# Sharing the low-half subtraction of a hybrid encoder kernel between VectorE and GpSimd

## The chip, the core and the metric

The kernel runs on one core of a Trainium2 chip. The metric is the device time of one execution in microseconds, as the median of several runs. A core has a matmul engine (TensorE, PE in the rows, its weight loads PEld), VectorE (DVE), ScalarE (ACT), GpSimd (POOL) and SyncE (SP), whose queue issues most DMAs. Each engine executes its own instructions in order and waits on semaphores for the others.

## The reference

Two layers on 256 tokens of width 1024. Each adds a mixer and a feed-forward part to the residual `h`. Cut to its core:

```python
xn = rms_norm(h, norm_mix_g[l])
proj = xn @ w_in + b_in                      # 1024 x 6144
q, k, v, u_f, u_x, u_g, gates = split(proj)
y_a = neighbourhood_attention(q, k, v, rpb)  # 8 heads, 4 x 16 window, bias
y_b = fourier_mix(u_f)                       # real part of a 2-D DFT
y_c = recurrent_branch(u_x, u_g, ...)        # conv, two RG-LRU scans, GeLU gate
y_br = einsum('bskc,kcd->bskd', stack(y_a, y_b, y_c), w_branch)
h += sum(sigmoid(gates) * y_br) @ w_out
xn = rms_norm(h, norm_ffn_g[l])
h += swiglu(xn)                              # layer 0: dense, width 3072
h += moe_swiglu(xn)                          # layer 1: top 2 of 8 experts, width 1536
out = rms_norm(h, final_g)
```

## The kernel before, in words

All weights are fp32 and stream from HBM once, in 496 **units** of 128 partitions x 1024 columns (512 KB each): 68 for mixer 0, 72 for the dense layer, 68 for mixer 1 and 36 for each of 8 experts. Constants `BASE_MIX`, `BASE_FF` and `BASE_MOE` (208) number them through.

A unit passes through four engines. SyncE's queue (`load`, L282) fetches it into a slot of a ring, 6 slots of the tile `raw` before the experts, 18 in them (6 of `raw` and 12 in `mix`, which the mixers no longer need). It may refill a slot when the unit that was there has been split, told by the semaphore `lo_done`. ScalarE (`hi`, L448) rounds it to the matmul's reduced format: `w_hi`. It waits for the data and for `unit_used` of the unit four before, since `w_hi` and `w_lo` have 4 slots (`RH`). VectorE (`lo`, L754) waits for `hi_done` and makes the rest, `w_lo = raw - w_hi`, in one instruction on 1024 columns. TensorE (`split`, L1249) waits for `lo_done` and does every product in three passes: hi by hi, hi by lo, lo by hi (`mm3`). In the mixers and the dense layer a unit is mostly 24 matmuls of 256 columns, in the experts 6 of 512. ScalarE and VectorE prepare units three ahead (`AHEAD`) of the one that TensorE is at.

The order of all other work is written out by hand between the units: in each stage's loop over `k`, VectorE does its `lo` and then what the index calls for (`AT_F1`, `AT_CONV`, `AT_LF`, `AT_ATT` and so on: Fourier copies, convolution, gates and scans, attention's score addition, maximum and normalisation). In the experts' loop (`turn`, one turn an expert) VectorE also does the product of the SwiGLU halves, the low half of its transpose, copies for the gathered rows, the one-hot matrix `g_t`, and the additions of the scattered rows to `h`; nearly all of these read PSUM (tile `ps`) with at most one operand in SBUF, while `w_lo` has both in SBUF.

GpSimd has little to do: it issues the loads of the row vector `row` (`load_row`, L406), adds the window's mask to the attention bias table in four instructions a mixer (`mask_tables`, L412), as soon as a pair of heads has landed (`bias_in[hp]`), and once subtracts the first half of `yl`.

Of the kernel before, what the change touches and what calls it, by code (L numbers as in the profile page):

```python
# [39 lines left out]
RAW_MOE = 18  # L40
RH = 4

AHEAD = RH - 1


# [16 lines left out]

AT_F1, AT_F2, AT_LF, AT_LB, AT_GELU, AT_ATT = 8, 12, 16, 25, 34, 28
AT_CONV = 9

UNITS_ATT = [(hp, t) for hp in range(HEADS // 2) for t in range(TT)]
NA = len(UNITS_ATT)
# [36 lines left out]
def build(nc, x, norm_mix_g, w_in, b_in, rpb, conv_w, conv_b, lru_wa, lru_ba, lru_wx, lru_bx,  # L104
# [12 lines left out]
    with ExitStack() as ctx:  # L117
# [95 lines left out]

        raw_full = [sem(f"raw_full{i}") for i in range(RAW)]
        mix_full = [sem(f"mix_full{i}") for i in range(RAW_MOE - RAW)]
        hi_done, lo_done, unit_used = sem("hi_done"), sem("lo_done"), sem("unit_used")

        ident_in, const_in, vec_in, rw_in = sem("ident_in"), sem("const_in"), sem("vec_in"), sem("rw_in")
        x_in = [sem(f"x_in{t}") for t in range(TT)]
        bias_in = [sem(f"bias_in{hp}") for hp in range(HEADS // 2)]  # L220
        wlru_in, row_in = sem("wlru_in"), sem("row_in")
        vec_t, col_ok, lam_act, col2_ok, zeroed = sem("vec_t"), sem("col_ok"), sem("lam_act"), sem("col2_ok"), sem("zeroed")
        eps_ok, bias_ok = sem("eps_ok"), sem("bias_ok")

# [56 lines left out]
        def _(sp):  # L281
            def load(base, k, src, i=0, per=0):  # L282

                u = base + k
                ring = RAW_MOE if u >= BASE_MOE else RAW
                dst, arrived, _ = place(u)
                if u >= ring:
                    sp.wait_ge(lo_done, i * per + (u - ring + 1))
                sp.dma_start(dst.rearrange("p (k n) -> p k n", k=src.shape[1]), src).then_inc(arrived, 16)

            def square(w, r, c):
# [5 lines left out]
            def load_tables(l, k):  # L297

                if 0 <= k < 4:
                    g, hh = k // 2, k % 2  # L300
                    w = (lru_wa, lru_wx)[g]
                    for d in range(2):
                        sp.dma_start(wlru[hh * HD:(hh + 1) * HD, d, g, :, :],
                                     w[l, d, hh::2, :, :].rearrange("m c o -> c m o")).then_inc(wlru_in, 16)
                elif 4 <= k < 4 + HEADS:

                    hd = k - 4
                    for r in range(2):
                        src = bass.AP(rpb.tensor, ((l * HEADS + hd) * (2 * KH_MAX - 1) + KH_MAX - ROWS + 1 - r) * P,
                                      [[1, GRID_W], [P, BT_SLOTS], [1, GRID_W]])  # L310
                        sp.dma_start(bias_t[r * GRID_W:(r + 1) * GRID_W, hd * BT_SLOTS:(hd + 1) * BT_SLOTS, :],
                                     src).then_inc(bias_in[hd // 2], 16)

            def load_vectors():

# [52 lines left out]
            def experts(p):  # L368
                base = BASE_MOE + p * E * U_EX
                if p == 0:  # L370

                    sp.wait_ge(lo_done, BASE_MOE)
                with sp.Fori(0, E) as e:
                    k = 0
                    gu, dn = moe_w_gu[0, e], moe_w_down[0, e]
                    for what, s in (("gu", 0), ("gu", 1), ("dn", 0), ("gu", 2), ("dn", 1), ("dn", 2)):
                        if what == "gu":
                            for c in (s, FE_STEPS + s):
                                for r in range(4):
                                    load(base, k, square(gu, r, c), e, U_EX)  # L380
                                    k += 1
                        else:
                            for r in range(4):
                                load(base, k, wide(dn, 4 * s + r), e, U_EX)
                                k += 1
# [17 lines left out]

        @block.gpsimd
        def _(pool):
            def load_row(src, offset, read=None, count=0):  # L406

                if read is not None:
# [3 lines left out]
            def mask_tables(l, hp):  # L412

                pool.wait_ge(const_in, 16)
                pool.wait_ge(bias_in[hp], 16 * 4 * (l + 1))
                n = 2 * BT_SLOTS
                m = cst[:, C_MASK:C_MASK + GRID_W].unsqueeze(1).to_broadcast([P, n, GRID_W])
                pool.tensor_tensor(bias_t[:, n * hp:n * hp + n, :], bias_t[:, n * hp:n * hp + n, :], m,
                                   ALU.add).then_inc(bias_ok, 1)

            def mixer(l):
                load_row(b_in, l * IN_COLS + 2 * BR, normed, 2 * TT * (2 * l + 1))
                for hp in range(HEADS // 2):
                    mask_tables(l, hp)
                load_row(norm_ffn_g, l * D, evac_d, evacs(DVE_EVACS, l, GROUPS.index(V)))

            load_row(norm_mix_g, 0)
            pool.memset(ux_t[:, :, :], 0.0).then_inc(zeroed, 1)
            mixer(0)
            load_row(norm_mix_g, D, normed, 2 * TT * 2)  # L430
            mixer(1)
            load_row(final_g, 0, normed, 2 * TT * 4)

            pool.wait_ge(hnh_ok, 1)
            pool.tensor_tensor(ylf[:, 0:D], gflat[:, 0:D], yhf[:, 0:D].bitcast(F32),
                               ALU.subtract).then_inc(hnl_pool, 1)


        @block.scalar
# [305 lines left out]
        def _(dve):  # L745
# [8 lines left out]
            def lo(base, k, i=0, per=0):  # L754

                u = base + k
                dve.wait_ge(hi_done, i * per + (u + 1))
                dve.tensor_tensor(w_lo[:, u % RH, :], place(u)[0],  # L758
                                  w_hi[:, u % RH, :].bitcast(F32), ALU.subtract).then_inc(lo_done, 1)

            def norm(n):
                for t in range(TT):
# [477 lines left out]
        def _(pe):  # L1240
# [7 lines left out]

            def split(base, k, i=0, per=0):  # L1249
                u = base + k  # L1250
                pe.wait_ge(lo_done, i * per + (u + 1))
                return w_hi[:, u % RH, :], w_lo[:, u % RH, :]

            def unit_columns(base, k, r, banks, xs, width, i=0, per=0, last=None):
# [378 lines left out]
```

## Time and profile before

| | |
|---|---|
| median of 3 runs | 1180.34 us (1177.63 to 1181.73) |
| profiled execution: its time, its span | 1180.34 us, 1178.5 us |
| PE, DVE, ACT, POOL busy | 1133.8, 879.0, 721.2, 23.8 us |
| mean granted clock of TensorE | 0.991 of full speed |
| HBM read | 269.84 MB |

Busy time of PE counts matmuls whose ends are modelled and which overlap; the distance between two starts tells more than a duration. An engine's busy time over the whole span says little here, since the four stages are bound differently, so stretches are read one by one. A row of a timeline that ends in x2 or x3 is several instructions merged: its length runs from the first one's start to the last one's end. Where two engines' rows have the same time, their starts and ends can be compared directly.

### The profile page before, as it was taken

What the parts mean: (1) busy time and instruction counts of PE and PEld (TensorE: products, weight loads), DVE (VectorE), ACT (ScalarE), POOL (GpSimd) and SP (SyncE); (2) the same over time, 40 slices, a digit from 0 to 9 for tenths busy, and PEclk for the clock granted to TensorE, in tenths of its full rate; (3) what the DMA queues carried; (4) which work ended last, traced back from release to release, by engine and by line L of the source; (5) the groups of instructions that cost most, each with busy time, mean ns of one, the idle gap of its engine ahead of it and who ended that gap; (6) DMA issues with size and microseconds to landing.
All of it is one profiled execution on the core that took longest, in us unless ns stands there. A gap on an engine that the chain in (4) does not pass through costs nothing.

```text
span 1178.5 us, 19502 instructions
## 1 busy us (share of the span) xinstructions
PE 1133.8 (96%) x7004; PEld 994.2 (84%) x7004; DVE 879.0 (75%) x1049; ACT 721.2 (61%) x941; POOL 23.8 (2%) x21
## 2 busy tenths in 40 slices
PE   7989999989999998999999989999999999999995
PEld 6979889979999997989889958888888888888883
DVE  4956885854544466666885869999999999999985
ACT  4447764445444345357764457777777878777774
POOL 0300000000000000200000000000000000000000
PEclk9989999999999999999999999999999999999998
DMA  9945445555655667745445398999999999999940
GB/s 280 255 138 180 125 143 179 168 172 181 192 169 165 204 199 190 209 152 179 126 144 178 109 339 298 342 323 347 331 333 337 327 337 322 350 318 352 325 165 38
DMA packets 137897, 271.70 MB, mean 231 GB/s; under 512 B 26424, under 2 KB 26736, under 8 KB 137840
## 3 DMA queue, kind: packets, MB, share of 16 engines
q1 hardware_dynamic: 136832, 267.26, 69.5%
q0 software_dynamic: 1008, 3.67, 1.0%
q8 instruction: 37, 0.61, 0.2%
q14 instruction: 20, 0.16, 0.0%
HBM read 269.84 MB, written 1.05 MB: 230 GB/s over the span
## 4 chain that ended last, share of the span: by engine, by line
PE 85%; DVE 9%; ACT 3%; issue 2%; DMA 1%; DVEq 0%; ACTq 0%; POOLq 0%
PE ps L1245 26%; PE ps L1247 25%; PE ps L1246 25%; DVE w_lo L758 4%; DVE h L1124 2%; PE ps L1358 1%; ACT w_hi L456 1%; PE ps L1306 1%; PE ps L1491 1%; PE ps L1492 1%; PE ps L1471 1%; DMA row<-in_norm_mix_g_dram 1%; PE ps L1470 1%; PE ps L1386 1%; PE ps L1397 1%
## 5 line engine op out<-in xcount | busy, mean ns | idle before, releaser
L758 DVE TENSOR_TENSOR w_lo<-raw,w_hi 128x1024 fp32r<-128x1024 f32 x304 | 372.5, 1239 | 198.8 <-ACT w_hi L456 193.8
L456 ACT ACTIVATE w_hi<-raw 128x1024 fp32r<-128x1024 f32 x304 | 317.8, 1058 | 256.4 <-PE ps L1247 244.4
L1245 PE MATMUL ps<-xh,w_hi 128*128 128x256 f32 x1024 | 292.8, 286 | 0.1
L1247 PE MATMUL ps<-xh,w_lo 128*128 128x256 f32 x1024 | 290.1, 283 | 0.0
L1246 PE MATMUL ps<-xl,w_hi 128*128 128x256 f32 x1024 | 290.1, 283 | 0.0
L758 DVE TENSOR_TENSOR w_lo<-mix,w_hi 128x1024 fp32r<-128x1024 f32 x192 | 230.7, 1222 | 29.1 <-ACT w_hi L456 24.0
L456 ACT ACTIVATE w_hi<-mix 128x1024 fp32r<-128x1024 f32 x192 | 203.7, 1061 | 72.1 <-PE ps L1247 72.0
L1245 PE MATMUL ps<-w_hi,xh 128*128 128x512 f32 x512 | 203.7, 398 | 0.8 <-issue 0.2
L1247 PE MATMUL ps<-w_hi,xl 128*128 128x512 f32 x512 | 199.9, 390 | 0.0
L1246 PE MATMUL ps<-w_lo,xh 128*128 128x512 f32 x512 | 199.7, 390 | 0.0
L1245 PEld LDWEIGHTS ps<-xh,w_hi 128*128 128x128 f32 x1024 | 196.7, 192 | 3.0 <-issue 2.1
L1246 PEld LDWEIGHTS ps<-xl,w_hi 128*128 128x128 f32 x1024 | 196.7, 192 | 0.3
L1247 PEld LDWEIGHTS ps<-xh,w_lo 128*128 128x128 f32 x1024 | 196.5, 192 | 0.0
L1245 PEld LDWEIGHTS ps<-w_hi,xh 128*128 128x128 f32 x512 | 96.3, 188 | 26.3 <-DVE w_lo L758 5.9
L1245 PE MATMUL ps<-w_hi,yh 128*128 128x512 f32 x288 | 115.4, 401 | 0.8 <-DVE yl L1100 0.2
L1247 PEld LDWEIGHTS ps<-w_hi,xl 128*128 128x128 f32 x512 | 96.2, 188 | 20.7
L1247 PE MATMUL ps<-w_hi,yl 128*128 128x512 f32 x288 | 112.6, 391 | 0.0
L1246 PE MATMUL ps<-w_lo,yh 128*128 128x512 f32 x288 | 112.4, 390 | 0.0
L1246 PEld LDWEIGHTS ps<-w_lo,xh 128*128 128x128 f32 x512 | 96.5, 188 | 18.8
L1245 PEld LDWEIGHTS ps<-w_hi,yh 128*128 128x128 f32 x288 | 54.2, 188 | 14.2 <-issue 4.1
L1247 PEld LDWEIGHTS ps<-w_hi,yl 128*128 128x128 f32 x288 | 54.1, 188 | 11.7
L1246 PEld LDWEIGHTS ps<-w_lo,yh 128*128 128x128 f32 x288 | 54.2, 188 | 10.1
(202 smaller groups left out, 1121.8 us busy)
## 6 DMA issues: line engine op xcount, KB each, us to landing
mix<-in_moe_w_gu_dram SPq DMA_DIRECT2D x112, 512.0 KB, 5.3
raw<-in_w_in_dram SPq DMA_DIRECT2D x96, 512.0 KB, 4.1
raw<-in_moe_w_gu_dram SPq DMA_DIRECT2D x80, 512.0 KB, 5.7
mix<-in_moe_w_down_dram SPq DMA_DIRECT2D x80, 512.0 KB, 4.6
raw<-in_ffn_w_gu_dram SPq DMA_DIRECT2D x48, 512.0 KB, 3.9
raw<-in_w_branch_dram SPq DMA_DIRECT2D x24, 512.0 KB, 3.4
raw<-in_ffn_w_down_dram SPq DMA_DIRECT2D x24, 512.0 KB, 4.9
raw<-in_w_out_dram SPq DMA_DIRECT2D x16, 512.0 KB, 3.4
```

The source lines that it names most:

```text
L456: act.activation(w_hi[:, u % RH, :], src, ACT.Copy).then_inc(hi_done, 1)
L758: dve.tensor_tensor(w_lo[:, u % RH, :], place(u)[0], w_hi[:, u % RH, :].bitcast(F32), ALU.subtract).then_inc(lo_done, 1)
L1124: dve.tensor_tensor(h[:, t, 512 * half:512 * half + 512], ps[:, (6, 7, 4, 5)[q], :], h[:, t, 512 * half:512 * half + 512], ALU.add).then_i ...
L1245: mm(dst, ah, bh, start=first, stop=False, skip_group_check=True)
L1246: mm(dst, ah, bl, start=False, stop=False, skip_group_check=True)
L1247: return mm(dst, al, bh, start=False, stop=last, skip_group_check=True)
L1306: ins = pe.transpose(ps[:, 4 + c // 2, at:at + P], hn[:, t, P * c:P * c + P], ident)
L1358: ins = mm(ps[q, 4 + 2 * g + m // 2, SEQ * (m % 2):SEQ * (m % 2) + SEQ], wlru[q, d, g, m, :], conv_t[q, m, :], start=True, stop=True)
L1386: ins = mm(ps[HD * hh:HD * hh + HD, 6, P * t:P * t + P], v_t[:, kt, HD * hd:HD * hd + HD], pt_t[:, hh, P * kt:P * kt + P], start=(kt == 0) ...
L1397: ins = pe.transpose(ps[:, 7, at:at + P], p_t[:, j % 2, hh, P * kt:P * kt + P], ident)
L1470: mm(ps[:, 6 + half, :], g_t[:, t, :], yhf[:, o:o + 512], start=(t == 0), stop=False)
L1471: ins = mm(ps[:, 6 + half, :], g_t[:, t, :], ylf[:, o:o + 512], start=False, stop=(t == TT - 1))
```

## The change

The subtraction is cut by columns. VectorE does columns 0 to `cut`, GpSimd columns `cut` to 1024, with `cut` 512 before the experts and 704 in them. Semaphore `lo_done` becomes `lo_dve` and `lo_pool`, and TensorE and the loads wait for both. GpSimd gets loops that go through all units, with its other work set between them: the `b_in` row at unit 3, mask additions at units 14, 16, 18 and 20, the `norm_ffn_g` row at 28. The four semaphores `bias_in[hp]` become one.

```diff
+CUT, CUT_MOE = 512, 704
...
+AT_MASK = (14, 16, 18, 20)
...
                 if u >= ring:
-                    sp.wait_ge(lo_done, i * per + (u - ring + 1))
+                    sp.wait_ge(lo_dve, i * per + (u - ring + 1))
+                    sp.wait_ge(lo_pool, i * per + (u - ring + 1))
...
         def _(pool):
+            def lo(base, k, i=0, per=0):
+
+                u = base + k
+                cut = CUT_MOE if base >= BASE_MOE else CUT
+                pool.wait_ge(hi_done, i * per + (u + 1))
+                pool.tensor_tensor(w_lo[:, u % RH, cut:], place(u)[0][:, cut:],
+                                   w_hi[:, u % RH, cut:].bitcast(F32), ALU.subtract).then_inc(lo_pool, 1)
...
-                pool.wait_ge(bias_in[hp], 16 * 4 * (l + 1))
+                pool.wait_ge(bias_in, 16 * 2 * (HEADS * l + 2 * hp + 2))
...
             def mixer(l):
-                load_row(b_in, l * IN_COLS + 2 * BR, normed, 2 * TT * (2 * l + 1))
-                for hp in range(HEADS // 2):
-                    mask_tables(l, hp)
-                load_row(norm_ffn_g, l * D, evac_d, evacs(DVE_EVACS, l, GROUPS.index(V)))
+                for k in range(U_MIX):
+                    if k == 3:
+
+                        load_row(b_in, l * IN_COLS + 2 * BR, normed, 2 * TT * (2 * l + 1))
+                    if k in AT_MASK:
+                        mask_tables(l, AT_MASK.index(k))
+                    if k == 28:
+                        load_row(norm_ffn_g, l * D, evac_d, evacs(DVE_EVACS, l, GROUPS.index(V)))
+                    lo(BASE_MIX[l], k)
+
+            def dense():
+                for k in range(8):
+                    lo(BASE_FF, k)
+                load_row(norm_mix_g, D, normed, 2 * TT * 2)
+                with pool.Fori(0, FF_STEPS - 1) as i:
+                    for k in range(12):
+                        lo(BASE_FF + 8, k, i, 12)
+                for k in range(4):
+                    lo(BASE_FF + U_FF - 4, k)
+
+            def experts(p):
+                with pool.Fori(0, E) as e:
+                    for k in range(U_EX):
+                        lo(BASE_MOE + p * E * U_EX, k, e, U_EX)
...
             def lo(base, k, i=0, per=0):
 
                 u = base + k
+                cut = CUT_MOE if base >= BASE_MOE else CUT
                 dve.wait_ge(hi_done, i * per + (u + 1))
-                dve.tensor_tensor(w_lo[:, u % RH, :], place(u)[0],
-                                  w_hi[:, u % RH, :].bitcast(F32), ALU.subtract).then_inc(lo_done, 1)
+                dve.tensor_tensor(w_lo[:, u % RH, 0:cut], place(u)[0][:, 0:cut],
+                                  w_hi[:, u % RH, 0:cut].bitcast(F32), ALU.subtract).then_inc(lo_dve, 1)
...
             def split(base, k, i=0, per=0):
                 u = base + k
-                pe.wait_ge(lo_done, i * per + (u + 1))
+                pe.wait_ge(lo_dve, i * per + (u + 1))
+                pe.wait_ge(lo_pool, i * per + (u + 1))
```

On GpSimd's queue, at the start of mixer 0, stood before:

```order
L410 DMA row<-in_b_in_dram 128x1024 [waits normed]
L418 ISA
L418 TENSOR_TENSOR mix<-mix,cst 128x768 [waits bias_in0,const_in]
L418 TENSOR_TENSOR mix<-mix,cst 128x768 [waits bias_in1,const_in]
L418 TENSOR_TENSOR mix<-mix,cst 128x768 [waits bias_in2,const_in]
L418 TENSOR_TENSOR mix<-mix,cst 128x768 [waits bias_in3,const_in]
L410 DMA row<-in_norm_ffn_g_dram 128x1024 [waits evac_d]
```

and stands now:

```order
L414 TENSOR_TENSOR w_lo<-raw,w_hi 128x512 [waits hi_done] x3
L421 DMA row<-in_b_in_dram 128x1024 [waits normed]
L414 TENSOR_TENSOR w_lo<-raw,w_hi 128x512 [waits hi_done] x11
L429 TENSOR_TENSOR mix<-mix,cst 128x768 [waits bias_in,const_in]
L414 TENSOR_TENSOR w_lo<-raw,w_hi 128x512 [waits hi_done] x2
L429 TENSOR_TENSOR mix<-mix,cst 128x768 [waits bias_in,const_in]
```

The `b_in` load is behind three halves of `w_lo`, and 11 more stand between it and the first mask addition (two between each of the next). In the second place, GpSimd's queue from the last mask addition of mixer 1 before:

```order
L418 TENSOR_TENSOR mix<-mix,cst 128x768 [waits bias_in3,const_in]
L410 DMA row<-in_norm_ffn_g_dram 128x1024 [waits evac_d]
L410 DMA row<-in_final_g_dram 128x1024 [waits normed]
L435 TENSOR_TENSOR yl<-gates,yh 128x1024 [waits hnh_ok]
```

and, from the end of mixer 1 to the first halves of the experts' loop, now:

```order
L414 TENSOR_TENSOR w_lo<-raw,w_hi 128x512 [waits hi_done] x40
L421 DMA row<-in_final_g_dram 128x1024 [waits normed]
L466 TENSOR_TENSOR yl<-gates,yh 128x1024 [waits hnh_ok]
L454 UNCONDITIONAL_BRANCH
L454 ISA
L414 TENSOR_TENSOR w_lo<-raw,w_hi 128x320 [waits hi_done]
L413 REGISTER_ALU
L414 TENSOR_TENSOR w_lo<-raw,w_hi 128x320 [waits hi_done]
```

The subtraction into `yl` is followed by the experts' loop, whose 36 halves a turn have 320 columns. In the third place, the middle of a turn on VectorE (units 12 to 14; `h` is the addition of scattered rows, `REGISTER_ALU` computes a wait's value), stood before:

```order
L1124 TENSOR_TENSOR h<-ps,h 128x512 [waits sc_ps]
L757 REGISTER_ALU
L758 TENSOR_TENSOR w_lo<-mix,w_hi 128x1024 [waits hi_done]
L1123 REGISTER_ALU
L1124 TENSOR_TENSOR h<-ps,h 128x512 [waits sc_ps]
L1123 REGISTER_ALU
L1124 TENSOR_TENSOR h<-ps,h 128x512 [waits sc_ps]
L757 REGISTER_ALU
L758 TENSOR_TENSOR w_lo<-mix,w_hi 128x1024 [waits hi_done]
L1100 TENSOR_TENSOR yl<-ps,yh 128x512 [waits ah_ok]
```

and stands now:

```order
L1161 TENSOR_TENSOR h<-ps,h 128x512 [waits sc_ps]
L794 REGISTER_ALU
L795 TENSOR_TENSOR w_lo<-mix,w_hi 128x704 [waits hi_done]
L1160 REGISTER_ALU
L1161 TENSOR_TENSOR h<-ps,h 128x512 [waits sc_ps]
L1160 REGISTER_ALU
L1161 TENSOR_TENSOR h<-ps,h 128x512 [waits sc_ps]
L794 REGISTER_ALU
L795 TENSOR_TENSOR w_lo<-mix,w_hi 128x704 [waits hi_done]
L1137 TENSOR_TENSOR yl<-ps,yh 128x512 [waits ah_ok]
```

Nothing is moved there; the instructions on `w_lo` have 704 columns instead of 1024.

## Rows read from the trace of the kernel before

**Rows 1.** The page, part 1: busy time, share of the span, instructions.

```profile
PE 1133.8 (96%) x7004; PEld 994.2 (84%) x7004; DVE 879.0 (75%) x1049; ACT 721.2 (61%) x941; POOL 23.8 (2%) x21
```

**Rows 2.** Source line 1577, one group a turn: min/median/max ns, first and last start.

```profile
L1577 PE MATMUL ps<-cst,g_t x16: 270/272/274, 733.3 to 1130.1; 128*128 128x128 f32 x16
```

**Rows 3.** Busy us of engines in seven expert turns; clock, DMA share, GB/s.

```profile
733.10:1130.00 396.90, 395.70 (x1808) 321.95 (x1807) 364.18 (x372) 304.36 (x343) 0.00 (x0) 1.00 0.95 333
```

**Rows 4.** Timeline of PE in one turn: start us, us, what.

```profile
882.12 0.39 PE L1245 MATMUL ps<-w_hi,xh 128*128 128x512 f32 x1
882.34 0.39 PE L1246 MATMUL ps<-w_lo,xh 128*128 128x512 f32 x1
```

**Rows 5.** Waits: engine and line, waited for; us in total, times, longest.

```profile
PEld ps L1245 <- DVE w_lo L758: 5.9, 16, 0.5
...
PEld ps L1358 <- DVE yl L914: 3.9, 1, 3.9
...
PEld ps L1374 <- DVE small L933: 2.8, 4, 1.2
```

**Rows 6.** Groups of the seven turns: busy us, mean ns, idle before.

```profile
L758 DVE TENSOR_TENSOR w_lo<-mix,w_hi 128x1024 fp32r<-128x1024 f32 x169 | 203.0, 1222 | 25.4 <-ACT w_hi L456 20.9
L456 ACT ACTIVATE w_hi<-mix 128x1024 fp32r<-128x1024 f32 x168 | 178.2, 1061 | 62.9 <-PE ps L1247 62.9
...
L758 DVE TENSOR_TENSOR w_lo<-raw,w_hi 128x1024 fp32r<-128x1024 f32 x84 | 100.9, 1224 | 7.3 <-ACT w_hi L456 3.5
...
L1124 DVE TENSOR_TENSOR h<-ps,h 128x512 f32<-128x512 f32 x28 | 18.0, 684 | 0.0
...
L1078 DVE TENSOR_SCALAR g_t<-cst,small 128x128 fp32r<-128x128 f32 x14 | 4.2, 342 | 0.0
```

**Rows 7.** Timeline of POOL: start us, us, what, idle before.

```profile
35.63 2.30 POOL L418 TENSOR_TENSOR mix<-mix,cst 128x768 f32<-128x768 f32 x1 [22.72 <-DMA mix<-in_na_rpb_dram]
41.26 2.85 POOL L418 TENSOR_TENSOR mix<-mix,cst 128x768 f32<-128x768 f32 x1 [3.33 <-DMA mix<-in_na_rpb_dram]
...
479.19 1.85 POOL L418 TENSOR_TENSOR mix<-mix,cst 128x768 f32<-128x768 f32 x1 [5.16 <-DMA mix<-in_na_rpb_dram]
...
693.47 2.37 POOL L435 TENSOR_TENSOR yl<-gates,yh 128x1024 fp32r<-128x1024 f32 x1
```

**Rows 8.** Timeline of DVE at the same moments.

```profile
34.98 1.23 DVE L758 TENSOR_TENSOR w_lo<-raw,w_hi 128x1024 fp32r<-128x1024 f32 x1 [1.57 <-ACT w_hi L456]
36.12 1.83 DVE L812 TENSOR_SCALAR small<-small 128x16 f32<-128x16 f32 x1
...
41.16 4.02 DVE L758 TENSOR_TENSOR w_lo<-raw,w_hi 128x1024 fp32r<-128x1024 f32 x2
...
479.36 2.77 DVE L758 TENSOR_TENSOR w_lo<-raw,w_hi 128x1024 fp32r<-128x1024 f32 x1 [0.45 <-ACT w_hi L456]
...
693.15 1.29 DVE L1130 COPY gates<-ps 128x512 f32<-128x512 f32 x2 [0.53 <-PE ps L1306]
...
694.75 2.18 DVE L1135 TENSOR_TENSOR yl<-gates,yh 128x1024 fp32r<-128x1024 f32 x1
```

**Rows 9.** Busy us of engines in a stretch of mixer 1.

```profile
566.00:582.00 16.00, 16.00 (x135) 14.90 (x134) 13.94 (x22) 12.02 (x21) 0.00 (x0) 1.00 0.44 132
582.00:606.00 24.00, 21.76 (x185) 19.67 (x185) 21.92 (x33) 14.78 (x31) 0.00 (x0) 1.00 0.45 134
```

**Rows 10.** Timeline of POOL: its row loads.

```profile
12.37 0.53 POOL L410 DMA_DIRECT2D row<-in_b_in_dram  x1 [9.44 <-DVE gates L769]
...
251.42 0.53 POOL L410 DMA_DIRECT2D row<-in_norm_mix_g_dram  x1 [159.53 <-DVE gates L769]
462.55 0.53 POOL L410 DMA_DIRECT2D row<-in_b_in_dram  x1 [210.60 <-DVE gates L769]
```

**Rows 11.** Timeline of DVE near the start.

```profile
16.64 1.22 DVE L758 TENSOR_TENSOR w_lo<-raw,w_hi 128x1024 fp32r<-128x1024 f32 x1
...
32.13 1.28 DVE L854 TENSOR_TENSOR mix<-ps,row 128x512 f32<-128x512 f32 x2
```

More of the change, by code:

```diff
@@ L215, in build @@
         mix_full = [sem(f"mix_full{i}") for i in range(RAW_MOE - RAW)]
-        hi_done, lo_done, unit_used = sem("hi_done"), sem("lo_done"), sem("unit_used")
+        hi_done, lo_dve, lo_pool, unit_used = sem("hi_done"), sem("lo_dve"), sem("lo_pool"), sem("unit_used")
         ident_in, const_in, vec_in, rw_in = sem("ident_in"), sem("const_in"), sem("vec_in"), sem("rw_in")
         x_in = [sem(f"x_in{t}") for t in range(TT)]
-        bias_in = [sem(f"bias_in{hp}") for hp in range(HEADS // 2)]
-        wlru_in, row_in = sem("wlru_in"), sem("row_in")
+        bias_in, wlru_in, row_in = sem("bias_in"), sem("wlru_in"), sem("row_in")
         vec_t, col_ok, lam_act, col2_ok, zeroed = sem("vec_t"), sem("col_ok"), sem("lam_act"), sem("col2_ok"), sem("zeroed")
@@ L311, in load_tables @@
                         sp.dma_start(bias_t[r * GRID_W:(r + 1) * GRID_W, hd * BT_SLOTS:(hd + 1) * BT_SLOTS, :],
-                                     src).then_inc(bias_in[hd // 2], 16)
+                                     src).then_inc(bias_in, 16)
             def load_vectors():
@@ L370, in experts @@
                 if p == 0:
-                    sp.wait_ge(lo_done, BASE_MOE)
+                    sp.wait_ge(lo_dve, BASE_MOE)
+                    sp.wait_ge(lo_pool, BASE_MOE)
                 with sp.Fori(0, E) as e:
@@ L429, in _ @@
             mixer(0)
-            load_row(norm_mix_g, D, normed, 2 * TT * 2)
+            dense()
             mixer(1)
@@ L436, in _ @@
                                ALU.subtract).then_inc(hnl_pool, 1)
+            experts(0)
+            pool.wait_ge(cnt_ok, 1)
+            most = pool.value_load(cnt_i[0:1, 0:1], min_val=0, max_val=SEQ)
+            with pool.If(most > FIRST_SLOTS):
+                experts(1)
         @block.scalar
```

## The prediction

> **What bounds the kernel now.** I read the page's shares first, then the stretch of the experts by itself, then who waits for whom, and last every place where GpSimd works beside VectorE. TensorE is busy 96% of the span, VectorE 75%, GpSimd 2% [rows 1]. The experts run in a loop of 8 turns of 36 units. The transposes at the loop's middle start at 733.3 us in the first turn and at 1130.1 in the last, so seven turns take 396.8 us and one takes 56.7 [rows 2]. In these seven turns TensorE is busy 395.7 of 396.9 us at full clock, VectorE 364.2 [rows 3]. A matmul of 512 columns follows the one before it after 0.22 to 0.23 us [rows 4]; 216 of them for the units and 16 for gather and scatter make 51 to 53 us of the 56.7, and the transposes most of the rest. TensorE is the bound, by little: VectorE is busy 52.0 of 56.7 us of a turn, so per unit it needs almost what TensorE needs. How little TensorE waits for VectorE stands in the waits: 5.9 us in 16 times for `w_lo` over the whole kernel, 3.9 once for the first Fourier result, 2.8 for attention's maxima [rows 5]. That sum, 12.6 us, is all that a relieved VectorE can give back.
>
> **What moves.** Each of the 496 subtractions that make `w_lo` is cut in two: VectorE keeps 512 of 1024 columns before the experts (208 units) and 704 in them (288 units), GpSimd gets the other 512 or 320. A unit is ready when both have counted. On VectorE a two-input instruction costs 1.222 us for 1024 columns and 0.684 for 512 [rows 6], so 1.05 ns a column: 704 columns cost 0.89 us and 512 cost 0.68. Seen alone VectorE saves 36 x 0.33 = 12 us a turn, which is far more than TensorE can take. On GpSimd the nearest rows are a subtraction of 1024 columns in 2.37 us and an addition of 768 in 1.85 [rows 7]. The line through them has 2.0 ns a column and 0.3 us ahead: 320 columns cost 0.97 us, 512 cost 1.35. (By the smaller assumption, nothing ahead and 2.4 ns a column from the 768 form, 320 cost 0.78.) Beside one another both would be well under TensorE's 1.36 us for a unit.
>
> **But they do not run beside one another.** This is the step on which the sum rests. GpSimd's addition that starts at 479.19 and ends at 481.04 has VectorE's `w_lo` subtraction beside it from 479.36: that takes 2.77 us where it takes 1.22 elsewhere, and ends 1.09 us after GpSimd's end. The `yl` subtraction at 694.75 takes 2.18 and ends 1.09 after GpSimd's end at 695.84 [rows 7, 8]. So VectorE stood still until GpSimd was done. The other way round: VectorE's subtraction of 34.98 ends at 36.21 and GpSimd's addition beside it takes 2.30 us, ending 1.72 after it; the one at 41.26, started while a subtraction ran from 41.16 to about 42.37, takes 2.85 and ends 1.74 after it. Even a 16-column tensor_scalar took 1.83 us [rows 8]. Reads from PSUM are not held up: the two copies from PSUM at 693.15 beside GpSimd take 1.29 us together, about twice 0.68 less their overlap.
>
> Both new halves read two operands in SBUF, are released by the same count of `hi_done`, and so meet on every unit. The pair then costs the sum. After a GpSimd end VectorE's 1024 columns took 1.09, so 704 take 1.09 - 320 x 1.05 ns = 0.75, and 512 take 0.55. After a VectorE end GpSimd's 768 columns took 1.73, so 320 take 1.73 - 448 x 2.0 ns = 0.84, and 512 take 1.22. A unit of the experts needs 1.59 us of this shared time, one before them 1.77.
>
> **The experts.** 36 x 1.59 = 57.3 us, and 0.6 for the two `g_t` instructions, which read SBUF too: 57.9 us a turn if all other VectorE work (all PSUM reads) is hidden under GpSimd's halves. VectorE's other work is 364.2 - 303.9 = 60.3 us in seven turns, 8.6 a turn [rows 3, 6]; if none is hidden the turn is 57.3 + 8.6 = 65.9. In between I followed units 10 to 15 with these four prices, where one product, four additions to `h` and one subtraction, all from PSUM, stand between the halves: after VectorE's half of unit 11, for instance, GpSimd takes the 0.84 us of its half and VectorE's product of 0.69 lies beside it, but after two additions GpSimd has just begun the half after the next, and VectorE stands until that ends. Six units came to 10.6 us instead of 9.5, so about a third of the 3.2 us of other work there stays visible. A third of 8.0 is 2.7: 57.9 + 2.7 = 60.6 us a turn, 3.9 over 56.7. TensorE's own 56 us fit under it and it will wait on nearly every unit. Eight turns: +31 us. The ends are 57.9 (+10 us) and 65.9 (+74 us); with the cheap price of GpSimd's 320 columns (0.65 after a VectorE end) the shared time is 36 x 1.40 + 0.6 = 51.0, TensorE stays the bound and nothing changes.
>
> The Trainium skill, "SBUF — State Buffer", section "Who interferes with whom", says that a VectorE instruction with at most one SBUF input outside the two-port modes does not contend with GpSimd. The copies at 693.15 agree; no row shows one that adds PSUM to SBUF, as the additions to `h` do. By the rule these are free and the turn is the one above; against it they are a rival, below. "GPSIMD Engine Reference", section 3.1, gives 4.497 us for 2048 columns of a two-input fp32 operation; with the 2.37 for 1024 that makes 2.08 ns a column, and an estimate of 0.90 us for 320 instead of 0.97, some 2.5 us a turn less.
>
> **The dense layer.** From the norm ahead of it to the norm behind it are 211 us [rows 10], 2.9 for each of 72 units, against 1.77 of shared time, and a prefetch of three units over the chain of ScalarE's 1.06 [rows 6], then at most 0.6 of waiting, then 1.35 on GpSimd. No change: +-1 us.
>
> **The mixers.** Where VectorE is idle half of the time the same holds. Where it is full it does not. From 566 to 606 us VectorE is busy 35.9 of 40 and TensorE 37.8 [rows 9]. About 12 units fall there: VectorE saves 12 x 0.54 = 6.5 us, GpSimd brings 12 x 1.22 = 14.6, of which at most some 7 lie beside attention's PSUM addition and its reduction. Net +1 to +8 us on VectorE, less 4 us that it has idle: 0 to +4. The convolution and Fourier stretch (units 9 to 16) is the same kind, 0 to +4. I take +1.25 each, for two mixers +5 us in all; ends -6 (all of the attention and Fourier waits go) and +16.
>
> **What is moved on GpSimd's queue.** The `b_in` row load, issued at 12.37 us, now stands behind three halves, the third of which can start no earlier than VectorE's third subtraction does now, at 16.64 [rows 10, 11]. With 1.35 for it and 0.5 of waiting the load goes out at 18.5. It is read by VectorE at 32.13 [rows 11], some 14 us later: hidden, as long as it lands within that. The mask additions now come at units 14, 16, 18, 20 instead of as they land, and attention reads them from unit 28: hidden, but each is 1.73 us of shared time in a full stretch (in the +5). The two halves before the first expert turn stand behind the `yl` subtraction, which TensorE awaits anyway. The DMA queue now waits for both counts before it refills a slot; with a ring of 18 slots (6 before the experts) about 1 us later costs nothing.
>
> **Sum.** The profiled execution took 1180.34 us (span 1178.5), which is the median of the runs. 1180.3 + 31 + 5 + 0 = 1216 us.
>
> **Rivals.**
> 1. *Faster: the sharing costs less than a unit of TensorE.* GpSimd's 320 columns have no fixed part, so a pair takes 1.40. Then VectorE is relieved and of the 12.6 us of waits a part goes: 1172 to 1178, say 1174. For it: the two GpSimd rows that fix the line are different forms. Against: 2.37 for 1024 is 2.31 ns a column and 1.85 for 768 is 2.41, so there is a fixed part. Chance 0.09. It decides where the pair is under about 1.5 us.
> 2. *No change.* The pair lies between 1.5 and 1.57, or VectorE and GpSimd drift apart so that few halves meet; mixers gain what the experts lose: 1180. Chance 0.06. Against it: one count releases both.
> 3. *Slower by much: additions of PSUM to SBUF are held up as well.* Then the turn is 65.9 and the products and the h additions wait in addition behind GpSimd: +9.2 x 8 + 10 in the mixers = 1264. For it: the additions have one SBUF operand. Against: the copies are not held. Chance 0.10.
> 4. *Slower by little:* PSUM work hides whole, 57.9 a turn, mixers unchanged: 1190. It is the low end of my own case.
> My case (shared time bounds the experts, 1188 to 1250): 0.75.
>
> The range: 0.10 above and 0.09 below would be left out at 1186 to 1255. A change under 0.3% (3.5 us) is about what can't be told from none here. Faster 0.09, same 0.06, slower 0.85.
>
> **What would show it.** In the changed profile VectorE's `w_lo` rows in the experts should have a mean near 1.5 us, not 0.89, and GpSimd's near 1.5 to 1.7, not 0.97, in turns; the distance between expert turns should be 60.6 us; TensorE should wait at the first matmul of most units for `w_lo`; ends of the two engines' halves should alternate, 0.75 and 0.84 apart. The dense layer's length should not move. I am wrong if the halves have their undisturbed lengths side by side, if turns stay at 56.7, or if most of the loss stands before 690 us.

## The result and the profile after

The changed kernel takes 1208.4 us (median of 4 runs, 1204.2 to 1209.3) against 1179.7 us before: 28.7 us slower, ratio 1.0242 with a 95% interval of 1.0219 to 1.0264. Forecast were 1216 us in a range of 1186 to 1255. Whole, with its profiled span of 1206.5 us, the page reads so (busy us, share, instructions):

```profile
PE 1143.2 (95%) x7004; PEld 996.0 (83%) x7004; DVE 870.6 (72%) x1049; ACT 722.0 (60%) x941; POOL 782.2 (65%) x517
```

VectorE's busy time has fallen by 8 us only [rows 1], although it has 39% fewer columns of `w_lo` to make, and GpSimd's has risen by 758. By the lengths of undisturbed instructions VectorE should have lost 208 x 0.54 + 288 x 0.33 = 207 us. What is missing of these 207 us is time in which it stands still inside its instructions. The groups by source line (min/median/max ns, first and last start, forms) of the changed kernel, VectorE's share and then GpSimd's, show it:

```profile
L795 DVE TENSOR_TENSOR w_lo<-raw,w_hi x304: 658/693/2294, 11.6 to 1166.0; 128x512 fp32r<-128x512 f32 x104, 128x704 fp32r<-128x704 f32 x48
L795 DVE TENSOR_TENSOR w_lo<-mix,w_hi x192: 874/1134/1571, 729.7 to 1185.9; 128x704 fp32r<-128x704 f32 x192
...
L414 POOL TENSOR_TENSOR w_lo<-raw,w_hi x304: 858/1739/2273, 11.1 to 1165.3; 128x512 fp32r<-128x512 f32 x104, 128x320 fp32r<-128x320 f32 x48
L414 POOL TENSOR_TENSOR w_lo<-mix,w_hi x192: 856/1523/1589, 730.5 to 1186.2; 128x320 fp32r<-128x320 f32 x192
```

VectorE's 704 columns take 0.87 us at best and up to 1.57, GpSimd's 320 columns 0.86 at best and 1.52 in the median. How the two lie against one another stands in the timeline of one turn (start us, us; x6 is six instructions merged), first VectorE's rows, then GpSimd's:

```profile
905.15 9.01 DVE L795 TENSOR_TENSOR w_lo<-mix,w_hi 128x704 fp32r<-128x704 f32 x6
...
905.93 8.97 POOL L414 TENSOR_TENSOR w_lo<-mix,w_hi 128x320 fp32r<-128x320 f32 x6
```

Six units in 9.0 us, 1.50 us a unit on either engine, with VectorE's row starting 0.78 us ahead of GpSimd's: they take turns. VectorE's last half ends at 914.16 and GpSimd's at 914.90, so GpSimd ends 0.74 us after VectorE (forecast 0.84) and VectorE 0.76 after GpSimd (forecast 0.75). Forecast for the pair was 1.59. TensorE needs 1.36 us a unit here and is held back by that.

Once a turn it is held back by more. Behind the two instructions that make `g_t`, which read SBUF, TensorE stops for `w_lo`. The rows are `g_t` on VectorE before and after, GpSimd's halves beside it, TensorE's stop, and the waits for `w_lo` in the whole changed kernel:

```profile
911.92 0.60 DVE L1078 TENSOR_SCALAR g_t<-cst,small 128x128 fp32r<-128x128 f32 x2
...
875.18 1.81 DVE L1115 TENSOR_SCALAR g_t<-cst,small 128x128 fp32r<-128x128 f32 x2
...
874.64 2.27 POOL L414 TENSOR_TENSOR w_lo<-mix,w_hi 128x320 fp32r<-128x320 f32 x2
...
879.04 0.50 PE L1282 MATMUL ps<-w_hi,xh 128*128 128x512 f32 x1 [1.48 <-DVE w_lo L795]
...
PEld ps L1282 <- DVE w_lo L795: 14.2, 8, 1.9
```

The two `g_t` instructions take 1.81 us instead of 0.60, and the `w_lo` behind them comes late. These eight waits are 14.2 us, where the kernel before had 5.9 in 16 [rows 5]. By the waits, these 8.3 us more are the larger part of the 12.7 that the experts lose.

Where the 28 us stand is read from the first reciprocal of each norm, which ends a stage (before: 248.0, 459.1, 689.5 and 1172.4 us), with the length of an expert turn from the transposes at its middle:

```profile
251.05 0.17 DVE L801 RECIPROCAL small<-small 128x1 f32<-128x1 f32 x1 [0.41 <-ACT small L507]
...
463.49 0.16 DVE L801 RECIPROCAL small<-small 128x1 f32<-128x1 f32 x1 [0.41 <-ACT small L507]
...
704.77 0.16 DVE L801 RECIPROCAL small<-small 128x1 f32<-128x1 f32 x1 [0.24 <-ACT small L507]
...
1200.34 0.16 DVE L801 RECIPROCAL small<-small 128x1 f32<-128x1 f32 x1 [1.60 <-ACT small L507]
...
L1615 PE MATMUL ps<-cst,g_t x16: 270/271/272, 748.4 to 1157.7; 128*128 128x128 f32 x16
```

| us | before | after | forecast of the difference |
|---|---|---|---|
| to the norm behind mixer 0 | 248.0 | 251.1 (+3.1) | +2.5 |
| dense layer | 211.1 | 212.4 (+1.3) | 0 |
| mixer 1 | 230.4 | 241.3 (+10.9) | +2.5 |
| experts (and the way to the last norm) | 482.9 | 495.6 (+12.7) | +31 |
| one expert turn | 56.7 | 58.5 | 60.6 |

So the total was near and its parts were not: the experts cost less than half of what I gave them, mixer 1 four times as much. Of the 28.0 us in the table, 15.3 stand before the experts, and "most of the loss stands before 690 us" was one of the signs by which I had said I would be wrong. Mixer 1's part is seen in the waits (us in total, times, longest), where the Fourier result (L951 is before's L914) is now awaited twice, once in each mixer, not once [rows 5]:

```profile
PEld ps L1396 <- DVE yl L951: 11.6, 2, 5.9
PEld ps L1412 <- DVE small L970: 6.7, 5, 1.9
```

and in stretches of 5 us there (PE, PEld, DVE, ACT, POOL busy, granted clock, DMA share, GB/s):

```profile
515.00:520.00 5.00, 4.21 (x36) 4.00 (x34) 4.90 (x12) 0.25 (x1) 0.00 (x0) 1.00 0.37 108
520.00:525.00 5.00, 0.26 (x2) 0.27 (x4) 3.53 (x4) 4.98 (x7) 3.17 (x2) 0.80 0.47 112
525.00:530.00 5.00, 5.00 (x26) 2.73 (x26) 4.35 (x4) 0.66 (x1) 5.00 (x4) 0.52 0.41 124
530.00:535.00 5.00, 5.00 (x28) 3.77 (x25) 0.00 (x0) 2.63 (x6) 1.46 (x1) 1.00 0.54 184
```

TensorE did almost nothing from 519.2 to 524.7 us, and the granted clock was 0.52 in the 5 us after, which is the lower level, 1.2 GHz. The wait is paid for a second time. What held VectorE up before it is in its own rows:

```profile
503.15 4.31 DVE L922 SCALAR_TENSOR_TENSOR mix<-mix,col 128x256 f32<-128x256 f32 x4
507.50 1.66 DVE L795 TENSOR_TENSOR w_lo<-raw,w_hi 128x512 fp32r<-128x512 f32 x1
509.08 4.30 DVE L922 SCALAR_TENSOR_TENSOR mix<-mix,col 128x256 f32<-128x256 f32 x4
...
514.82 1.66 DVE L922 SCALAR_TENSOR_TENSOR mix<-mix,col 128x256 f32<-128x256 f32 x4
```

Four taps of the convolution take 1.66 us when GpSimd is idle (the last row) and 4.3 when it isn't: 2.6 us lost, twice, to

```profile
502.64 2.33 POOL L429 TENSOR_TENSOR mix<-mix,cst 128x768 f32<-128x768 f32 x1
504.92 1.47 POOL L414 TENSOR_TENSOR w_lo<-raw,w_hi 128x512 fp32r<-128x512 f32 x1
507.14 1.47 POOL L414 TENSOR_TENSOR w_lo<-raw,w_hi 128x512 fp32r<-128x512 f32 x1 [0.75 <-ACT w_hi L492]
508.57 2.31 POOL L429 TENSOR_TENSOR mix<-mix,cst 128x768 f32<-128x768 f32 x1
511.81 1.30 POOL L414 TENSOR_TENSOR w_lo<-raw,w_hi 128x512 fp32r<-128x512 f32 x1 [0.92 <-ACT w_hi L492]
```

a mask addition and a half of `w_lo` each, the former now in the middle of the convolution. The half at 507.14 lies beside VectorE's own `w_lo` of 507.50, which takes 1.66 us where 512 columns take 0.69 in the median.

### The profile page after: what moved, and what is told of

It reads as the page before. It is cut to its first block, busy times and chain, and to the rows that moved or that the text cites. A ratio compares the mean times of both kernels' runs of the same rounds, so it can differ in the third digit from the quotient of the medians.

```text
span 1206.5 us, 21334 instructions
## 1 busy us (share of the span) xinstructions
PE 1143.2 (95%) x7004; PEld 996.0 (83%) x7004; DVE 870.6 (72%) x1049; ACT 722.0 (60%) x941; POOL 782.2 (65%) x517
## 3 DMA queue, kind: packets, MB, share of 16 engines
q0 software_dynamic: 1008, 3.67, 1.0%
## 4 chain that ended last, share of the span: by engine, by line
PE 61%; DVE 22%; issue 8%; ACT 7%; DMA 1%; DVEq 0%; SPq 0%; ACTq 0%
PE ps L1282 19%; PE ps L1284 18%; PE ps L1283 18%; DVE w_lo L795 9%; ACT w_hi L492 3%; DVE mix L922 2%; DVE h L1161 1%; DVE g_t L1115 1%; PE ps L1396 1%; DVE yl L1137 1%; DVE gates L806 1%; PE ps L1529 1%; PE ps L1530 1%; PE ps L1519 1%; PE ps L1508 1%
## 5 line engine op out<-in xcount | busy, mean ns | idle before, releaser
L414 POOL TENSOR_TENSOR w_lo<-raw,w_hi 128x512 fp32r<-128x512 f32 (+1 forms) x304 | 495.4, 1640 | 329.7 <-ACT w_hi L492 327.4
L795 DVE TENSOR_TENSOR w_lo<-raw,w_hi 128x512 fp32r<-128x512 f32 (+1 forms) x304 | 308.4, 1029 | 236.8 <-ACT w_hi L492 235.9
L414 POOL TENSOR_TENSOR w_lo<-mix,w_hi 128x320 fp32r<-128x320 f32 x192 | 262.2, 1383 | 56.8 <-ACT w_hi L492 54.1
L795 DVE TENSOR_TENSOR w_lo<-mix,w_hi 128x704 fp32r<-128x704 f32 x192 | 229.4, 1230 | 22.9 <-ACT w_hi L492 22.9
L1282 PE MATMUL ps<-w_hi,xh 128*128 128x512 f32 x512 | 206.1, 403 | 11.9 <-DVE w_lo L795 10.8
L1282 PEld LDWEIGHTS ps<-w_hi,xh 128*128 128x128 f32 x512 | 96.2, 188 | 46.0 <-DVE w_lo L795 14.2
```

The source lines that it names most:

```text
L414: pool.tensor_tensor(w_lo[:, u % RH, cut:], place(u)[0][:, cut:], w_hi[:, u % RH, cut:].bitcast(F32), ALU.subtract).then_inc(lo_pool, 1)
L795: dve.tensor_tensor(w_lo[:, u % RH, 0:cut], place(u)[0][:, 0:cut], w_hi[:, u % RH, 0:cut].bitcast(F32), ALU.subtract).then_inc(lo_dve, 1)
L1282: mm(dst, ah, bh, start=first, stop=False, skip_group_check=True)
```

## The experiments

In all of them the stages are read as above. "Before" was timed beside each run; its medians lay between 1179.7 and 1180.3 us.

**The cut in the experts alone, and before them alone.** The first has `CUT` at 1024, and GpSimd's queue before the experts as in the kernel before. The second has `CUT_MOE` at 1024. In each, GpSimd's count for the stage without a cut is given by one tiny memset.

```diff
-CUT, CUT_MOE = 512, 704
+CUT, CUT_MOE = UNIT, 704        # and GpSimd's lo() returns at once before the experts
...
-CUT, CUT_MOE = 512, 704
+CUT, CUT_MOE = 512, UNIT        # and no lo() of GpSimd in the experts
```

> The subtraction is cut (704 and 320 columns) in the experts alone; before them VectorE does all 1024 and GpSimd's queue is as in the kernel before. Of the 28 us that the change cost, the trace puts 15.3 ahead of the last row load (692.9 to 708.2 us) and about 13 behind it. Theory (the two engines' two-input reads of SBUF exclude each other, and each stage pays for itself): the mixers and the dense layer return to their old length, the expert turn stays at 58.5 us; 1180 + 13 = 1193 us. Rival (the stages are coupled: the experts are late only since the mixers leave them a late start or a stale prefetch, or the mixers' loss comes from something that both share): a time within 3 us of either 1180 or 1208.

> The cut (512 and 512) before the experts alone; in them VectorE does all 1024 columns and GpSimd nothing. Theory: the expert turn is back at 56.7 us, the row load behind mixer 1 stays at 708 us; 1180 + 15 = 1195 us, and this and the run with the cut in the experts alone add up to the whole change (13 + 15 = 28). My prediction on record had it the other way: 31 for the experts and 5 for the mixers, so by it this kernel takes 1185.

Measured: 1190.9 us (ratio 1.0084, 1.0064 to 1.0105) and 1198.6 us (1.0157, 1.0131 to 1.0183), so +10.8 and +18.5, together 29.3 against 28.7 for the whole. Stage by stage: with the cut in the experts, their stage takes 496.0 us and mixer 1 230.3; with the cut before them, the experts take 484.3 us, their turn 56.8, and mixer 1 241.9. The stages are independent, each pays for itself. The sum on record (experts 31, mixers 5) is refuted here: its 1185 for the second kernel was missed by 14 us.

**GpSimd busy, but not reading beside VectorE.** GpSimd's subtraction is replaced by one of a single column and two memsets; so 512 or 320 columns of `w_lo` are zero, and the low half of these weights is left out.

```diff
                 pool.wait_ge(hi_done, i * per + (u + 1))
-                pool.tensor_tensor(w_lo[:, u % RH, cut:], place(u)[0][:, cut:],
-                                   w_hi[:, u % RH, cut:].bitcast(F32), ALU.subtract).then_inc(lo_pool, 1)
+                pool.tensor_tensor(tick[:, u % RH, 0:1], tick[:, u % RH, 1:2], tick[:, u % RH, 2:3], ALU.subtract)
+                pool.memset(scratch[:, u % RH, :], 0.0)
+                pool.memset(w_lo[:, u % RH, cut:].bitcast(F32), 0.0).then_inc(lo_pool, 1)
```

> GpSimd's half keeps its place, its wait, its counting and about its length, but it reads nothing beside VectorE: one subtraction of a single column, then memsets of a scratch of 216 columns and of its part of w_lo (512 or 320 columns, set to zero, so that the low half of these columns is left out of the products). VectorE keeps its 512 or 704. Theory (reads exclude each other): VectorE's halves take 0.69 and 0.89 us again, the expert turn falls from 58.5 to at most 56.7 us (TensorE's bound, perhaps 56.2), the mixers lose their 15 us and some of the old waits of TensorE go too: 1165 to 1180 us. Rival (the loss comes from a second engine and a second count in the chain from w_hi to TensorE, whatever it does): it stays at 1200 to 1208 us.

Measured: 1160.6 us, ratio 0.9828 (0.9808 to 0.9848), 48 us under the changed kernel and a little under the expected range. GpSimd is busy 656 us, has more instructions than in the changed kernel, and stands at the same place in the chain with the same two counts. VectorE's group in the experts and TensorE's transposes:

```profile
L801 DVE TENSOR_TENSOR w_lo<-mix,w_hi x192: 872/892/895, 703.6 to 1141.2; 128x704 fp32r<-128x704 f32 x192
...
L1621 PE MATMUL ps<-cst,g_t x16: 270/270/271, 722.4 to 1113.7; 128*128 128x128 f32 x16
```

All 192 subtractions of 704 columns are within 0.87 and 0.90 us, where they were 0.87 to 1.57. A turn takes 391.3 / 7 = 55.9 us, and no wait for `w_lo` is left: this is TensorE's own bound. A second engine and a second count cost nothing; what GpSimd's halves read beside VectorE costs all of it. The mask additions still read in this run, at the units where the change put them. The run also gives what a relieved VectorE would be worth if it came free: 20 us against the kernel before by the medians. The profiled execution, the slowest of the four at 1164.5 us, is 16.1 us shorter than that of the kernel before, 8.5 of them in mixer 0, where the wait for the Fourier result and the low clock behind it vanish, and 6.4 in the experts.

**More columns for GpSimd in the experts.**

```diff
-CUT, CUT_MOE = 512, 704
+CUT, CUT_MOE = 512, 512
```

> The change, with the cut at 512 columns in the experts too, so GpSimd has 512 instead of 320. Theory (a pair costs the sum of both): from the measured 1.50 us a pair, VectorE loses 192 x 1.05 ns = 0.20 and GpSimd gains 192 x 2.0 ns = 0.38, so a pair takes 1.68 us and a turn 36 x 1.68 = 60.5 us plus up to 4 us of other work of VectorE that is not hidden: 61 to 65 us against 58.5; 1208 + 20 to 50 = 1228 to 1258 us. Rival (both run at once and the longer one sets the pace): GpSimd's 512 columns take 1.3 us alone, under TensorE's 1.36 a unit, so the turn stays at 58.5 and the time within 5 us of 1208.

Measured: 1260.9 us, ratio 1.0676 (1.0654 to 1.0698); a turn takes (1206.0 - 752.4) / 7 = 64.8 us. GpSimd's row in a turn, ten halves without a gap:

```profile
929.50 17.24 POOL L414 TENSOR_TENSOR w_lo<-mix,w_hi 128x512 fp32r<-128x512 f32 x10
```

1.72 us a unit against the expected 1.68; the undisturbed minimum of these 512 columns is 1.26 us in the same trace, which would have fitted under TensorE's 1.36. So the cost is not that of the longer of the two: the sum holds. The time is 3 us above the expected range, by turns at its upper end.

**Fewer, in all stages.**

```diff
-CUT, CUT_MOE = 512, 704
+CUT, CUT_MOE = 896, 896
```

> The change with the cut at 896 columns everywhere, so GpSimd has 128. From the four undisturbed GpSimd subtractions now seen (320 columns 0.86 us, 512 in 1.29, 768 in 1.85, 1024 in 2.37) 128 columns cost about 0.43 us alone and 0.30 behind a VectorE half; VectorE's 896 cost 0.96 behind a GpSimd half. Theory (a pair costs the sum): 1.26 us, no less than VectorE's 1.22 alone, under TensorE's 1.36: the turn is 56.7 to 57.5 us, the mixers lose a part of their 15 us; 1183 to 1195 us. Rival (the engines run at once, and it was only GpSimd's 0.86 and more that was late): GpSimd is done long before VectorE, VectorE is relieved by 12%, and the time falls below the kernel before: 1170 to 1178 us.

Measured: 1178.3 us, ratio 0.9984 (0.9970 to 0.9999), in neither range and nearer to the rival's. The mixers behaved as the theory has it (mixer 1 takes 234.2 us, 3.8 over before). The experts did not: a turn takes (1128.2 - 736.0) / 7 = 56.0 us, less than the 56.7 before. Two units of a plain stretch in this kernel and in the kernel before, and then a product of VectorE, which reads PSUM, with GpSimd's part beside it, say why:

```profile
904.84 2.61 DVE L795 TENSOR_TENSOR w_lo<-raw,w_hi 128x896 fp32r<-128x896 f32 x2
...
903.95 2.36 DVE L758 TENSOR_TENSOR w_lo<-raw,w_hi 128x1024 fp32r<-128x1024 f32 x2
...
907.38 0.68 DVE L1131 TENSOR_TENSOR gates<-ps,gates 128x512 f32<-128x512 f32 x1
...
907.39 0.47 POOL L414 TENSOR_TENSOR w_lo<-raw,w_hi 128x128 fp32r<-128x128 f32 x1 [0.89 <-ACT w_hi L492]
```

Two units that follow one another take 2.61 us with 896 columns on VectorE and 2.36 with all 1024, 1.31 against 1.18 a unit: in a plain stretch the pair costs more than VectorE alone, as its sum says, but less than TensorE's 1.36. Where VectorE does PSUM work, GpSimd's 128 columns (0.47 us) fit beside it, and there VectorE's own `w_lo` is shorter by 0.13 us an instruction (1.09 against 1.22). In the turn looked at, the two places where TensorE had waited for `w_lo` stood right behind such work, the additions to `h` (5.9 us in 16 times over the whole kernel, [rows 5]); in this run no such wait is left. The theory was right on the cost of a pair and wrong in taking it for the whole turn.

**Masks later, nothing else.** The kernel before, with

```diff
                 load_row(b_in, l * IN_COLS + 2 * BR, normed, 2 * TT * (2 * l + 1))
+                pool.wait_ge(yb_l, l + 1)
                 for hp in range(HEADS // 2):
                     mask_tables(l, hp)
```

> The kernel before with one wait more: GpSimd's four mask additions of each mixer wait until the Fourier branch is done (yb_l), and so no longer fall into the convolution and Fourier stretch of VectorE. In mixer 0 of the kernel before they hold VectorE up four times (a tensor_scalar by 1.7 us, a w_lo by 1.7, another by 0.9, the convolution by 1.6: 5.8 us), and TensorE then waits 3.9 us for the Fourier result and runs the next 5 us at half clock. Theory: the 3.9 us and the 2.5 to 4 us of the lower clock go, for a smaller delay later: mixer 0 (now 238 us to its end at 248.0) ends 5 to 8 us earlier, 1172 to 1175 us. Rival (the wait has another cause, such as the convolution itself): 1180 +-2.

Measured: 1174.0 us, ratio 0.9946 (0.9926 to 0.9966). The norm behind mixer 0 comes at 242.0 us, 6.0 earlier, the other stages are unchanged. TensorE's work behind the Fourier result, in the kernel before and in this one:

```profile
69.79 6.41 PE L1358 MATMUL ps<-mix,wlru 64*64 64x256 f32 x32 [3.67 <-DVE yl L914]
```

```profile
66.56 3.67 PE L1359 MATMUL ps<-mix,wlru 64*64 64x256 f32 x32
```

The 3.67 us of waiting are gone, and the same 32 matmuls take 3.67 us instead of 6.41, since the clock no longer falls (granted clock 0.86 and 0.50 in the kernel before from 65 to 75 us, 1.00 here). The wait and these 2.7 us are the 6 us gained. Four additions on an engine that was idle 98% of the time had cost the kernel before 6 us.

**Which part of mixer 1's loss is whose.** Three kernels on the one with the cut before the experts alone: masks at units 20, 22, 24, 26; units 8 to 20 of each mixer with 16 columns for GpSimd; and both (masks at 22, 24, 26, 28).

```diff
-AT_MASK = (14, 16, 18, 20)
+AT_MASK = (20, 22, 24, 26)
...
-                cut = CUT_MOE if base >= BASE_MOE else CUT
+                cut = CUT_MOE if base >= BASE_MOE else cut_of(base, k)   # 1008 for k in 8..20 of a mixer
```

> The kernel with the cut before the experts alone, with the mask additions at units 20, 22, 24, 26 instead of 14, 16, 18, 20. It tells how much of the mixers' loss belongs to the moved masks and how much to the halves. In the changed kernel two of the four additions of mixer 1 stand in the convolution stretch and hold VectorE up by about 2 x 1.7 us; the five or so halves there cost it as much or more. Theory (both are the same collision): TensorE's waits for the Fourier result fall from 5.7 and 5.7 to 2 to 3 each, 1198.6 - 5 to 8 = 1191 to 1194 us. Rival A (the masks are all of it): the waits vanish and the time is 1183 or less. Rival B (the halves are all of it): 1197 to 1200.

> The kernel with the cut before the experts alone, where in units 8 to 20 of each mixer GpSimd gets 16 columns instead of 512 (a token, so that the counts stay) and VectorE the other 1008. The masks stay where the change put them. Theory (the mixers' loss is the collision in the convolution and Fourier stretch, its wait of TensorE and the half clock behind it): the two waits for the Fourier result, 11.5 us together, fall to about 4, mixer 1 falls from 241.9 us between its norms to 232 to 236; 1184 to 1190 us. Rival (the loss lies in attention and the scans, units 25 to 46, where VectorE is full as well): the waits for the Fourier result fall, but mixer 1 stays above 238 us and the time above 1193.

> The kernel with the cut before the experts alone, with both changes of the last two runs: in units 8 to 20 of each mixer GpSimd has 16 columns, and the masks come at units 22, 24, 26, 28. So GpSimd hardly reads while VectorE is in the convolution and Fourier stretch. Each change alone brought mixer 1 from 241.9 us between its norms to 236.7 and 236.3 (230.4 in the kernel before). Theory (convolution stretch and attention both cost; attention's share is what stays): the waits for the Fourier result are gone, mixer 1 is 232 to 236 us, and the maxima of attention are awaited for 6 to 9 us; 1180 to 1186 us. Rival (all of the loss was in the convolution stretch): mixer 1 within 1 us of 230.4, and about 1172 to 1175 us, as with late masks alone.

| all in us | time | wait for the Fourier results | wait for attention's maxima | mixer 1 |
|---|---|---|---|---|
| cut before the experts | 1198.6 | 11.5 | 4.8 | 241.9 |
| masks late | 1190.3 | 4.2 | 8.9 | 236.7 |
| no halves in units 8 to 20 | 1188.3 | 5.3 | 5.5 | 236.3 |
| both | 1186.1 | none | 10.1 | 235.8 |
| kernel before | 1180 | 3.9 | 2.8 | 230.4 |

The first of the three is a little under its range and within neither rival's, the second in its range, the third at the upper end of its range. Ratios: 1.0078 (1.0052 to 1.0104), 1.0070 (1.0044 to 1.0096), 1.0051 (1.0031 to 1.0070). Masks and halves were both needed for the long wait; removing either takes most of it. The two together take little more, since what is left, 5.4 us of mixer 1, lies behind that stretch, in attention and the scans as far as the waits tell, where the masks have moved to as well; how much of it is the masks' and how much the halves' is not separated:

```profile
PEld ps L1414 <- DVE small L972: 10.1, 10, 2.5
```

**A version faster than both.** VectorE alone before the experts, masks behind the Fourier branch, and in the experts 128 columns for GpSimd; as a diff on the kernel with the cut in the experts alone:

```diff
-CUT, CUT_MOE = UNIT, 704
+CUT, CUT_MOE = UNIT, 896
...
                 load_row(b_in, l * IN_COLS + 2 * BR, normed, 2 * TT * (2 * l + 1))
+                pool.wait_ge(yb_l, l + 1)
```

> What the runs so far point to as faster than both: VectorE does all 1024 columns before the experts, the mask additions wait for the Fourier branch, and in the experts alone the cut is at 896 columns, where a turn took 56.0 us against 56.7. Theory (GpSimd's 128 columns fit into VectorE's PSUM work and its gaps, TensorE's bound is about 55.9): both gains add up, 1174.0 - 8 x 0.67 = 1168.7, 1167 to 1171 us. Rival (the short turns of the cut at 896 come from something that the halves before the experts do, or from the run): 1173 to 1175.

Measured: 1169.6 us, ratio 0.9911 (0.9891 to 0.9930). The transposes of its turns run

```profile
L1613 PE MATMUL ps<-cst,g_t x16: 270/270/271, 724.8 to 1117.0; 128*128 128x128 f32 x16
```

56.0 us apart. Both gains add up.

## Why the prediction was right, and where it was not

*TensorE is the bound, and a relieved VectorE is worth little.* Right for the experts, where TensorE's own turn is 55.9 us and 6.4 us were to be had. Too small in all: I took TensorE's waits for VectorE, 12.6 us, as all that could come back, and the run whose halves only write gained 20, or 16.1 in its profile. The clock that fell behind a wait was not in that sum; the kernel before paid 2.7 us for it in mixer 0 (6.41 us for matmuls of 3.67), and its rows (granted clock 0.50 from 70 to 75 us) were there to be read.

*Two-input reads of SBUF exclude each other.* Right, and shown: the halves alternate, and all of the loss goes when GpSimd's halves write only. Rival 3, that additions of PSUM to SBUF are held up too, is out. The 36 additions to `h` of the changed kernel, beside a GpSimd that is busy 352 of 409 us of seven turns, all took 0.67 to 0.69 us:

```profile
L1161 DVE TENSOR_TENSOR h<-ps,h x36: 673/679/691, 740.5 to 1195.1; 128x512 f32<-128x512 f32 x36
```

The Trainium skill, "SBUF — State Buffer", section "Who interferes with whom", has a VectorE instruction with at most one SBUF input, outside the two-port modes, not contend with GpSimd; by these 36 the trace agrees. It also says that VectorE's instructions with two SBUF inputs do not contend with a GpSimd instruction which only writes; the run with memsets agrees, with 192 subtractions within 0.03 us. Two operands in SBUF are not the whole of it, though: the `g_t` instruction reads one tile of SBUF beside a column of scalars and was held up too, 0.94 us in the mean of seven turns against 0.34 before. I had put it into the shared time at 0.6 us a turn, its undisturbed length.

*The price of a pair, 1.59 us.* Mis-sized: 1.50. GpSimd's part was priced by a line through two unlike instructions (0.3 + 320 x 2.0 ns is 0.94; the 0.97 came from rounding its slope). The undisturbed minima are now 0.45 us for 128 columns, 0.86 for 320, 1.26 for 512, so 0.86 stands where I had 0.97. The estimate from the Trainium skill, "GPSIMD Engine Reference", section 3.1, 0.90 us, was nearer.

*A turn of 60.6 us, the experts +31.* Mis-sized: 58.5 and +13. With the pair at 1.50, shared time is 36 x 1.50 + 0.6 = 54.6 us, less than TensorE's 55.9; so the pair bounds a turn in its plain stretches only, and elsewhere TensorE does. The third of VectorE's other work that I let stay visible would give 57.3 and is too small for this case by 1.2. A pair at 1.50 stood at the bound between my rivals 1 and 2, for which I had written a faster kernel or no change; it cost 13 us, since an average over the turn hides the places where VectorE is late, above all the one behind `g_t`. The sum carries at 512 columns, where shared time (36 x 1.72 = 62) is clearly over TensorE's.

*The mixers, +5 us.* Mis-sized: +14.0, and +15.1 in the profile of the run with the cut before the experts alone (its time is +18.5 in all). I had counted time on VectorE in the stretch of attention and given the convolution "the same kind". The step left out was that the masks, moved by the change into that stretch, and the halves meet the taps of the convolution one after another, that the Fourier result stands last in that queue, and that the wait for it (5.5 us) is followed by half clock. In mixer 0 the kernel before had that wait already, so it lost 3.1 us; in mixer 1 the wait is new, and it lost 10.9.

*The dense layer, 0 +-1.* +1.3 us, small as argued from its margin of 1.1 us a unit, but outside the +-1. *The moved loads* cost nothing: `b_in` was issued at 17.3 us (forecast 18.5) and no one waited for it.

*The signs.* The turns of the two engines came as named. The mean of VectorE's 704 columns in the seven turns was 1.23 and 1.36 us by tile (forecast near 1.5), GpSimd's 1.38 and 1.51 (forecast 1.5 to 1.7), so the halves met less often than on every unit. TensorE was to wait for `w_lo` at most units; the profile has such a wait once a turn. And the larger part of the loss stood before 690 us.

So the mechanism and the direction were right, and the total was held by two errors of opposite sign, -18 us in the experts against +9 in the mixers and +1 in the dense layer. That 1216 came so near to 1208 is luck.

## What to carry to other kernels

GpSimd is no second VectorE for an operation with two operands in SBUF: while it reads, VectorE's two-input instructions stand still (and here some with one SBUF tile, such as `g_t`), so sharing the work by columns costs the sum of both, and GpSimd takes about twice as long for the same columns (1.26 us for 512 against 0.68). What may go there is a share so small that it fits beside VectorE's PSUM work, or work that only writes. The same holds for the few instructions that GpSimd already has: look where they fall, and move them out of the stretches in which VectorE is full and TensorE is about to wait for it. When a wait of TensorE goes or comes, count the lower clock behind it as well.

## What the runs showed of the hardware that I had not expected

A mask addition on GpSimd held up a 16-column tensor_scalar by 1.7 us, which [rows 8] already showed; that four such collisions decide 6 us of a kernel, by a wait of 3.67 us and matmuls that take 6.41 us instead of 3.67 behind it, I had not expected. Nor that a collision can pay when GpSimd's part is small: in plain stretches 896 columns on VectorE and 128 on GpSimd take 1.31 us a unit against 1.18 for 1024 on VectorE, which TensorE's 1.36 still hides, and where VectorE reads PSUM the 12% that it gives away shorten its work, for a turn of 56.0 us instead of 56.7.
